# Expert weights in rows of 16 KB through nine double slots, and head scales applied behind the output products

**Profile.** How to read it: one execution, slowest core, us unless ns; L and a number is a source line. 1 busy time by engine, 2 the same in 40 slices (tenths; PEclk the granted TensorE clock), 3 DMA queues, 4 the chain that set the end, 5 groups by cost and what they waited for, 6 DMA issues and landing times.

```text
span 1119.1 us, 13187 instructions
## 1 busy us (share of the span) xinstructions
PE 1036.1 (93%) x5554; PEld 466.9 (42%) x5554; DVE 299.2 (27%) x703; ACT 137.8 (12%) x207; POOL 2.8 (0%) x12
## 2 busy tenths in 40 slices
PE   7999998999999999999898989898989899898886
PEld 6885754443434343434343434333333334343332
DVE  1987423132222212121212212120302021211223
ACT  3111312101010101101001010101010101001011
POOL 0000000000000000000000000000000000000000
PEclk9999999999999999999999999999999999999999
DMA  9953365999999999999999999999999999999994
GB/s 347 347 191 121 155 250 205 415 420 416 421 421 421 422 421 421 421 421 422 421 421 421 421 421 421 421 421 421 421 420 422 422 422 421 421 421 420 421 421 180
DMA packets 67678, 426.98 MB, mean 382 GB/s; under 512 B 7828, under 2 KB 8000, under 8 KB 18464
## 3 DMA queue, kind: packets, MB, share of 16 engines
q1 hardware_dynamic: 66000, 424.56, 92.2%
q10 hardware_dynamic: 1616, 1.52, 0.4%
HBM read 425.01 MB, written 1.05 MB: 381 GB/s over the span
## 4 chain that ended last, share of the span: by engine, by line
PE 65%; DMA 31%; issue 2%; SPq 1%; DVE 1%; ACT 0%; DVEq 0%
PE ps L1299 40%; DMA ring<-in_w 30%; PE ps L1028 5%; PE ps L1241 5%; PE ps L1345 4%; PE ps L1108 2%; PE ps L1014 2%; DMA ring<-in_w_in 1%; PE ps L1024 1%; PE ps L1327 1%; SPq L330 1%; PE ps L1071 1%; PE ps L1317 1%; PE ps L1269 0%; PE ps L1257 0%
## 5 line engine op out<-in xcount | busy, mean ns | idle before, releaser
L1299 PE MATMUL ps<-ring,xg 128*64 128x512 f32 x2112 | 482.4, 598 | 23.9 <-issue 11.5
L1299 PEld LDWEIGHTS ps<-ring,xg 128*64 128x64 f32 x2112 | 147.8, 137 | 295.1 <-issue 287.7
L1299 PE MATMUL ps<-ring,aT 128*64 128x512 f32 x960 | 221.0, 603 | 37.3 <-DMA ring<-in_w 22.4
L873 DVE TENSOR_TENSOR glu<-ps,b1T 128x256 f32<-128x256 f32 x64 | 24.2, 420 | 446.1 <-PE ps L1317 446.1
L1299 PEld LDWEIGHTS ps<-ring,aT 128*64 128x64 f32 x960 | 73.3, 138 | 161.9 <-issue 160.6
L912 DVE TENSOR_TENSOR h<-h,ps 128x512 f32<-128x512 f32 x64 | 44.0, 688 | 250.5 <-PE ps L1345 250.5
L1345 PE MATMUL ps<-y,gsel 128*128 128x512 f32 x128 | 70.7, 640 | 0.8 <-ACT y L561 0.8
L515 ACT ACTIVATE xg<-ps 128x512 f32<-128x512 f32 x30 | 17.9, 597 | 427.5 <-PE ps L1241 427.5
L1241 PEld LDWEIGHTS ps<-sel,n 128*128 128x128 f32 x480 | 55.8, 191 | 24.3 <-issue 24.3
L1241 PE MATMUL ps<-sel,n 128*128 128x128 f32 x480 | 61.6, 281 | 0.0
L1028 PE MATMUL ps<-nT,ring 128*128 128x256 f32 x256 | 56.6, 381 | 0.0
(11 more groups left out here) (196 smaller groups left out, 443.1 us busy)
## 6 DMA issues: line engine op xcount, KB each, us to landing
ring<-in_w SPq DMA_DIRECT2D x384, 1024.0 KB, 26.7
ring<-in_w_in SPq DMA_DIRECT2D x14, 1024.0 KB, 15.7
ring<-in_w_out SPq DMA_DIRECT2D x4, 1024.0 KB, 9.4
h<-in_x SPq DMA_DIRECT2D x2, 512.0 KB, 3.9
nrow<-in_norm_w ACTq DMA_DIRECT2D x1, 512.0 KB, 14.0
ring<-in_final_w SPq DMA_DIRECT2D x1, 512.0 KB, 28.7
out<-h SPq DMA_DIRECT2D x1, 512.0 KB, 3.1
out<-h SPq DMA_DIRECT2D x2, 256.0 KB, 2.9
```

The costliest lines, as they stand in the source:

```text
L873: last = w.tensor_tensor(dst[:, :, at], src[:, :, at], b1T[:, part, bass.ds(es[k], 1)].to_broadcast([P, 4, BLK]), ALU.add)
L1299: last = mm(ps[at, bank, :], x[:, chunk, at], ring[:, slot, part * CW:(part + 1) * CW], start=(chunk == 0), stop=(chunk == C - 1))
```

**Old kernel.**

- time, median of 3 (lowest to highest): 1122.91 us (1120.79 to 1123.28)
- the profiled execution: 1120.96 us, span 1119.1 us, mean granted clock 0.994
- TensorE busy: 1036.1 us, 93%
- VectorE / ScalarE busy: 299.2 us, 27% / 137.8 us, 12%
- HBM read: 425.01 MB, 381 GB/s over the span
- weight transfers: 384 of 1024 KB, median 26.7 us from issue to landing
- chain that ended last: PE 65%, DMA 31%, issue 2%

**Reference program.**

```python
o = o_f + o_b                                          # per head
o = o * lax.rsqrt(jnp.mean(o * o, axis=-1, keepdims=True) + EPS)
a_out = o * norm_w * silu(gz)
b_out = silu(layernorm(depthwise_conv(cv * sigmoid(cg))))
h = x + jnp.concatenate([a_out, b_out], axis=-1) @ w_out
n2 = _rmsnorm(h, norm2_w)
# moe(n2): logits = n2 @ router_w + router_b; softmax gates of the top 4 of 32
hdn = xb @ w1[e] + b1[e]                               # w1: 32 x 1024 x 2048
act = h_glu * sigmoid(1.702 * h_glu) * (h_lin + 1.0)   # clamped at 7
y_e = act @ w2[e] + b2[e]                              # w2: 32 x 1024 x 1024
y = _rmsnorm(h + moe(n2), final_norm_w)
```

**Patch.** Two consecutive units of one expert become one double slot of 2 MiB, 16 KB a partition, moved by one transfer; there are nine such slots. For this `w1` is read with 8 consecutive rows on each partition instead of rows 128 apart, and the normed rows are stored with their columns permuted to match. Doubles 9 to 17 and the last 24 of the 192 go in halves of 1 MiB (rows of 8 KB), each issued when its half of the slot is free; a whole double waits for two steps. The products of each head with `W_out` go to PSUM apart, and VectorE multiplies them by the head's scale for each token while adding them to `h`; the broadcast, its copy and its product go. The last block of columns of the second half of tokens is done in two quarters, and so are its transposes and logits. One small router operation is folded into a scan, and dummy products are added at the very start and behind the router's counts.

```diff
+OUT_PARTS = [(0, 1), (1, 1), (0, 0), (1, 0)]
+HEAD_BANKS = (4, 5, 3)
+HEAD_PARTS = [(t, half, hd, lo, hi) for t, half in ((0, 0), (0, 1), (1, 0), (1, 1))
+              for lo, hi in (((0, CW // 2), (CW // 2, CW)) if (t, half) == (1, 1) else ((0, CW),)) for hd in range(H)]
...
+HALF = 2
...
-UNITS = [(n, kind, c, k) for n, kind, c in STEP for k in range(2)]
-FIRST = [15, 6, 7, 8, 9, 10, 11, 0, 1, 12, 13, 14, 17, 16, 5, 3, 2, 4]
-FINAL = FIRST[len(UNITS) % SLOTS]
-X_RING = [s for s in FIRST if s != FINAL][:X_SLOTS]
+UNITS = [(n, kind, c // HALF, k) for n, kind, c in STEP if c % HALF == 0 for k in range(2)]
+DOUBLES = SLOTS // HALF
+X_DOUBLES = X_SLOTS // HALF
+FIRST = [3, 4, 5, 0, 6, 7, 8, 1, 2]
+FINAL = FIRST[len(UNITS) % DOUBLES]
+X_RING = [s for s in FIRST if s != FINAL][:X_DOUBLES]
+IN_HALVES = set(range(DOUBLES, 2 * DOUBLES)) | set(range(len(UNITS) - 24, len(UNITS)))
+
+
+def released(j, side):
+
+    return HALF * ((j - DOUBLES) // 2) + (HALF if side is None else side + 1)
+
+
+def transfers():
+
+    later = [(released(j, side), j // 2, side or 0, j, side) for j in range(DOUBLES, len(UNITS))
+             for side in ((0, 1) if j in IN_HALVES else (None,))]
+    return [(j, None) for j in range(DOUBLES)] + [(j, side) for *_, j, side in sorted(later, key=lambda x: x[:4])]
...
-    w1_v = w1.rearrange("e (c p) n -> e c p n", p=P)
-    w2_v = w2.rearrange("e (p c r) n -> e c p (r n)", p=P, r=ROWS)
+    w1_v = w1.rearrange("e (p c r) n -> e c p (r n)", p=P, r=HALF)
+    w2_v = w2.rearrange("e (p c r) n -> e c p (r n)", p=P, r=ROWS * HALF)
...
-            for i, (n, kind, c, k) in enumerate(UNITS):
-                slot = unit_slot(i)[0]
-                if i >= SLOTS:
-                    sp.wait_ge(s_mm, (i - SLOTS) // 2 + 1)
+            for j, side in transfers():
+                n, kind, c, k = UNITS[j]
+                slot = unit_slot(j, side or 0)
+                if j >= DOUBLES:
+                    sp.wait_ge(s_mm, released(j, side))
                 elif slot < 2 * N_IN - F_SLOTS:
                     sp.wait_ge(proj, N_IN)
                 elif slot < 2 * N_FRONT - F_SLOTS:
-                    half, part = (slot + F_SLOTS) // 2 - N_IN, slot % 2
-                    if part == 1:
-                        sp.wait_ge(oconv, 2 - half)
-                    else:
-                        sp.wait_ge(oproj, 3 + half)
+                    sp.wait_ge(hprod, H * (3, 5)[slot // 2 - 1])
                 elif slot < F_SLOTS:
                     sp.wait_ge(proj, slot // 2 + 1)
-                elif slot < 15:
+                elif slot < 16:
                     sp.wait_ge(prod, N_GROW + 2)
-                elif slot == 17:
+                else:
                     sp.wait_ge(lev, BASE + 1)
-                elif slot == 16:
                     sp.wait_ge(oms_ps, 1)
-                sp.dma_start(ring[:, slot], weight(2 * n + k, kind, c)).then_inc(full[slot], 16)
-            sp.wait_ge(s_mm, (len(UNITS) - SLOTS) // 2 + 1)
+                if side is None:
+                    sp.dma_start(ring[:, slot:slot + HALF].rearrange("p s n -> p (s n)"), weight(2 * n + k, kind, c))\
+                      .then_inc(full[slot], 16)
+                else:
+                    cols = slice(side * 4 * CW, (side + 1) * 4 * CW)
+                    sp.dma_start(ring[:, slot], weight(2 * n + k, kind, c)[:, cols]).then_inc(full[slot], 16)
+            sp.wait_ge(s_mm, released(len(UNITS), None))
...
-            act.wait_ge(obc_ps, 1)
-            a.activation(q[:], heads(pair(0)), ACT.Copy).then_inc(obc_ok, 1)
...
+            dve.wait_ge(o2_ok, 1)
+            dve.wait_ge(ev_dve, 2)
+            for hd in range(H):
+                last = w.scalar_tensor_tensor(out=cat[:, hd, :], in0=heads(pair(3))[:, hd, :], scalar=prmT[:, 28 + hd:29 + hd],
+                                              in1=gate[:, hd, :], op0=ALU.mult, op1=ALU.mult)
+            last.then_inc(cata_ok, 1)
             dve.wait_ge(ostd_ok, 1)
             w.reciprocal(orms[:, 8:16], orms[:, 0:8]).then_inc(orec_ok, 1)
-            dve.wait_ge(obc_ok, 1)
-            link(w.tensor_tensor(cv[:], heads(pair(3)), q[:], ALU.mult))
-            for hd in range(H):
-                last = w.scalar_tensor_tensor(out=cat[:, hd, :], in0=cv[:, hd, :], scalar=prmT[:, 28 + hd:29 + hd],
-                                              in1=gate[:, hd, :], op0=ALU.mult, op1=ALU.mult)
-            last.then_inc(cata_ok, 1)
-
-            def add_rows(t, half):
-                dve.wait_ge(oproj, 2 * t + half + 1)
+            dve.wait_ge(orec_ok, 1)
+            def conv_rows(order):
+                t, half = OUT_PARTS[order]
+                dve.wait_ge(oconv, order + 1)
                 cols = slice(half * CW, (half + 1) * CW)
-                w.tensor_tensor(h[:, t, cols], h[:, t, cols], ps[:, (4, 2)[half] + t, :], ALU.add).then_inc(h_ok, 1)
-
-            def rows_to_columns(t):
-                dve.wait_ge(hT_ps, 2 * t + 2)
-                w.tensor_copy(nT[:, 4:8, t * P:(t + 1) * P], ps[:, 6 * t + 1, :].rearrange("p (c t) -> p c t", c=4))\
-                 .then_inc(hT_dve, 1)
+                w.tensor_tensor(h[:, t, cols], h[:, t, cols], ps[:, (4, 2)[half] + t, :], ALU.add).then_inc(conv_added, 1)
+
+            def head_rows(order):
+                t, half, hd, lo, hi = HEAD_PARTS[order]
+                cols = slice(half * CW + lo, half * CW + hi)
+                dve.wait_ge(hprod, order + 1)
+                dve.wait_ge(hpart, order)
+                w.scalar_tensor_tensor(out=h[:, t, cols], in0=ps[:, HEAD_BANKS[order % 3], 0:hi - lo],
+                                       scalar=orms[:, 8 + hd * NT + t:9 + hd * NT + t], in1=h[:, t, cols],
+                                       op0=ALU.mult, op1=ALU.add).then_inc(hpart, 1)
+
+            def rows_to_columns(t, part):
+                dve.wait_ge(hT_ps, (2, 4 + part)[t])
+                bank, lo, hi = ((1, 0, 4), ((7, 0, 2), (1, 2, 4))[part])[t]
+                w.tensor_copy(nT[:, 4 + lo:4 + hi, t * P:(t + 1) * P],
+                              ps[:, bank, 0:(hi - lo) * P].rearrange("p (c t) -> p c t", t=P)).then_inc(hT_dve, 1)
...
-                w.scalar_tensor_tensor(out=n2[:, t, :], in0=h[:, t, :], scalar=ssum[:, 4 + t:5 + t], in1=nrow[:],
+                w.scalar_tensor_tensor(out=n2[:, t].rearrange("p (c q) -> p q c", c=C),
+                                       in0=h[:, t].rearrange("p (q c) -> p q c", c=C), scalar=ssum[:, 4 + t:5 + t],
+                                       in1=nrow[:].rearrange("p (q c) -> p q c", c=C),
...
-            add_rows(0, 0)
-            add_rows(0, 1)
-            rows_to_columns(0)
+            for order in range(len(OUT_PARTS)):
+                conv_rows(order)
+            dve.wait_ge(conv_added, len(OUT_PARTS))
+            for order in range(2 * H):
+                head_rows(order)
+            head_rows(8)
+            head_rows(9)
+            rows_to_columns(0, 0)
+            head_rows(10)
             row_scale(0)
-            dve.wait_ge(h_ok, 2)
+            dve.wait_ge(hpart, 8)
             normed_rows(0)
-            add_rows(1, 0)
+            head_rows(11)
+            head_rows(12)
+            head_rows(13)
             logit_rows(0)
-            add_rows(1, 1)
-            rows_to_columns(1)
+            for order in range(14, 18):
+                head_rows(order)
+            rows_to_columns(1, 0)
+            head_rows(18)
+            head_rows(19)
+            rows_to_columns(1, 1)
...
-            w.tensor_reduce(sm[:, 1, :], rt[:, 1], AX.X, ALU.add)
+            link(w.tensor_reduce(sm[:, 1, :], rt[:, 1], AX.X, ALU.add))
             for t in range(NT):
-                last = w.tensor_tensor_scan(rt[:, 3, t, :], ones[:, 0:E], rt[:, 2, t, :], 0.0, ALU.mult, ALU.add)
+                last = w.tensor_tensor_scan(rt[:, 3, t, :], ones[:, 0:E], rt[:, 2, t, :], sm[:, 1, t:t + 1], ALU.mult, ALU.add)
             link(last)
-            link(w.tensor_tensor(rt[:, 4], rt[:, 3], sm[:, 1, :].unsqueeze(2).to_broadcast([P, NT, E]), ALU.add))
-            link(w.scalar_tensor_tensor(out=rt[:, 6], in0=rt[:, 4], scalar=float(TOPK), in1=rt[:, 2],
+            link(w.scalar_tensor_tensor(out=rt[:, 6], in0=rt[:, 3], scalar=float(TOPK), in1=rt[:, 2],
...
+            def warm_up(n):
+
+                for _ in range(n):
+                    mm(ps[:, 7, 0:P], ones[:], ones[:], start=True, stop=True)
+
+            pe.wait_ge(fills, 2)
+            warm_up(20)
...
-            def out_part(t, half, lo, hi):
-                for c in range(lo, hi):
+            def conv_out(order):
+
+                t, half = OUT_PARTS[order]
+                for pos in (2 * (N_IN + half) + 1,):
+                    pe.wait_ge(*filled(pos))
+                for c in range(4, C):
                     last = mm(ps[:, (4, 2)[half] + t, :], cat[:, c, t * P:(t + 1) * P],
-                              ring[:, (2 * (N_IN + half) + c // 4) % F_SLOTS, (c % 4) * CW:(c % 4 + 1) * CW],
```

(152 more changed lines are left out.)

**Predicted.** The prediction took the weight stream to bound the kernel, with TensorE only a little behind. 12 us from rows plus 2.5 from the front minus 1 for empty queues gave 13.5 us less: 1109.5 us, range 1100 to 1119.

**Effect.** Change in run time: -0.56%.

| | before | after |
|---|---|---|
| time, median (lowest to highest), 6 runs each | 1122.80 us (1120.41 to 1123.28) | 1116.63 us (1114.04 to 1118.29) |
| ratio | 1 | 0.9944, 95% interval 0.9932 to 0.9955 |
| span of the profiled execution | 1119.1 us | 1114.4 us |
| mean granted clock | 0.994 | 0.985 |

A forecast was written before the change was run, and what follows sets the result against it.

The forecast's parts named there:

- longer rows: In the weight stream, 16 KB rows for 150 whole doubles were to run at 428 GB/s, 12 us less.
- the front: Before the first expert step, dropping the broadcast, quarters, one router step less and a full clock: together about 2.5 us less.
- empty queues: Near 230 us in the weight stream, coarser releases may leave the DMA queues empty, costing 1 us.
- a faster stream is passed on in full: At the expert steps, TensorE needs 53.28 us a pair against 59.8 us of stream, so gains pass through up to 472 GB/s.
- the full clock at the first gather: In the front, the first gather at full clock, 2.05 us against 3.36; part of the front's 2.5 us.
- The rival that did not come: w1's partitions 64 KB apart stream worse, at 387 GB/s: 53 us cost, time about 1170 us; slower had chance 0.09.

**Why the prediction was wrong: the stream got faster as forecast, and half of that was lost where the double slots begin and end.**

**What came out.** A gain of 13.4 us was forecast, as 12 us from longer rows, 2.5 us from the front (everything ahead of the first expert step) and 1 us lost again to empty queues. It was 6.2 us, less than half: 1116.6 us, inside the range of 1100 to 1119 but far from the 1109.5 that were named. The rows brought what was forecast. The main cause of the shortfall is a gap in the stream between 220 and 250 us, where transfers of 2 MiB begin: it holds 6.2 us of stream in the changed kernel's profile, and without it the kernel took 1112.5 us, 4 to 5 us less. The second is the tail, about 2 us.

**What makes the kernel faster.** It is bound by its stream of 402.7 MB of expert weights, and the stream runs at 427 to 428 GB/s with rows of 16 KB where it ran at 421 with rows of 8 KB. The prediction had worked out 428 GB/s from two rows of the profile before (2 KB rows at 387 GB/s, 8 KB rows at 421: a part for each byte and 9 ns for each row), and 12 us for 150 doubles. That step held: the rate itself came out. With everything behind the first nine doubles moved in rows of 8 KB, and the rest of the change kept, the kernel took 1124.0 us, ratio 1.0007 (0.9994 to 1.0021) to the kernel before: without the long rows the rest of the change brings nothing that could be measured. With transfers of 2 MiB throughout but `w1` in rows of 8 KB, the rate alternated, 420 to 421 GB/s for `w1` and 426 to 431 for `w2`, so of these two sizes it is the row and not the transfer that counts.

The Trainium skill, page "DMA: Bandwidth & Descriptors", section "Why a DMA increments its semaphore by 16 and not by 1", says that one descriptor moves one contiguous run of the last dimension. The trace agrees: 159 transfers of 2 MiB now have one row on each of 128 partitions where there were two, 20352 rows less, and the packets fell from 67678 to 44780; packets under 512 B make up nearly all of the rest. The same page of the Trainium skill, section "Where 436 GB/s comes from", puts the ceiling of the 16 ports at 435 GB/s; every rate measured in long stretches here lies under that, 421 and 428. The rule of that page of the Trainium skill in "Measured (HBM→SBUF, 128 partitions, SWDGE, issued from GpSimd)" asks for transfers of 1 MiB or more; here, issued from SyncE and with the queues full, 1 MiB and 2 MiB ran alike at 421 GB/s in rows of 8 KB.

**The step that failed: "Coarser releases may leave the queues empty for 1 us near 230 us".** This term was set at 1 us. In the changed kernel's profile 9.98 MB went through between 220 and 250 us instead of 12.58, which is 6.2 us of stream; the engines stood idle for some 4.6 us of that. Some 2 us of the 6.2 may be due to the step just ahead, which ran at the low clock in that profile (5.35 us instead of 3.65): in a profile with the same front and transfers and the full clock there, 10.80 MB went through, 4.2 us short. The mechanism was named, its size was not worked out. A whole double waits until two steps are done; TensorE begins a step every 4.0 to 5.9 us there and the stream takes 4.9 us for the weights of one, so the queue holds little more than the one step that the coarser wait takes away. The prediction could have read this from the trace of the kernel before: the first release came at 183.8 us and the tenth step was done near 227 us, and by then the stream had moved 43 / 5.0 = 8.6 of the ten steps' weights. With halves kept until double 35, when TensorE has pulled ahead, the stream stayed at 415 to 423 GB/s between 220 and 250 us and the kernel took 1112.5 us, ratio 0.9899 (0.9874 to 0.9923), 4 to 5 us less than the changed kernel, although 18 more doubles kept the short rows. This is the largest part of the shortfall.

**A term that was missing: the tail.** The prediction took it that a faster stream is passed on in full. With nine double slots the slots of one pair of experts come free two steps apart, and transfers issued in order of release put a half that is not yet needed ahead of one that is. The last step to wait for weights is then the fourth from the end, and TensorE needs 18 us from there, longer than the 12 us that the stream still takes. That step began 12.2 us before the last weights landed; it was 14.7 us in the kernel before, and 14.7 us again with the last 24 doubles issued in order of use. The difference is one transfer of 1 MiB. From the landing of the last weights to the end of the span it was 16.1 us before, 17.8 us after, and 15.7 us with the order of use, where the last step waited for its weights again; that kernel took 1113.0 us, ratio 0.991 (0.9889 to 0.9931). Some 2 us of its gain came, by its profile, from a smaller gap near 230 us and not from the tail. The order was also tried on top of the halves until double 35: in both profiles the last weights landed at 1093.4 us, and the span ended at 1109.2 us in order of use and at 1111.2 us in order of release. So the tail is worth about 2 us in the profiles; the medians, 1110.8 and 1112.5 us, agree but do not separate the two by themselves.

**The front.** 2.5 us were predicted. In the changed kernel's profile the first expert step did begin 2.1 us earlier (177.78 instead of 179.86). In the time this could not be found: the kernel before with only the ring and its rows changed took 1117.5 us, ratio 0.9944 (0.9926 to 0.9963), against 1116.6 and 0.9944 for the whole change. An interval of 2 us to either side cannot tell 2.5 us from nothing. Two things inside the front were misjudged. The normed rows are now stored permuted, and that product took 2.00 us instead of 1.28; it stands between the chosen experts and their ranks. And the full clock at the first gather (2.05 us instead of 3.36) was not a lasting gain: it came in two of six profiles with the dummy products, and in both the clock was low at the first step of the second pair instead. In the other four, with the low clock at the gather as before the change, the first expert step began between 178.56 and 179.13 us, 0.7 to 1.3 us earlier than before; the rest of the 2.1 us was luck.

**The rival that did not come.** That `w1`, with its partitions 64 KB apart instead of 8 KB, would stream worse: with everything behind the first nine doubles in halves, and this spacing, the long stretches ran at 421 GB/s, as before the change.

**What to carry to other kernels.**

In a stream bound by DMA, work out the price of a row from two row sizes already in the trace: a fixed 9 ns in 311 was found here, and rows of twice the length collected half of it, 1.5% of the stream's time. When transfers are made larger, count what the queue holds at the point where they begin: the coarser wait costs one small release, and it is free only if the consumer is already that far ahead; begin with small transfers until it is. At the end, issue in the order in which the consumer waits, and check which step waits last: behind it the stream's speed is worth nothing.

**What the runs showed of the hardware that was not expected.**

- Between 170 and 230 us TensorE's clock fell to the lower of its two levels (1.2 of 2.4 GHz) at one of two places in each profile, and in none at both: near the first gather (3.09 to 3.57 us for its 16 products, 2.05 at full clock), or at the second pair's first step (5.35 us instead of 3.65). Where it fell, TensorE had stood without a product for 0.7 to 1.1 us, or for 2.24 us, just before; but behind pauses of 0.74 and 2.24 us it also stayed at full. Of the six profiles that have the dummy products behind the router's counts, four show the first place and two the second, so these products did not keep the clock up reliably.
- With whole doubles TensorE waits up to 3.5 us at a time (2.7 us before), and its mean granted clock fell from 0.994 to 0.985; with everything behind the first nine in halves it was 0.996. No run shows that the longer waits lower the clock: with the last 24 doubles in order of use the longest wait behind 300 us was 2.6 us and the clock 0.989. What the lower clock costs was not tried either; in the long part the DMA share stayed at 1.01, so the stream was not held up by it there.
- A VectorE product of 128x1024 whose output is written with a stride of 128 elements took 2.00 us, and 1.28 us with a plain output.
